# A decoder step on one core: six streams of constant matmuls through TensorE are given up

## What was changed

`keep_streaming` and its six calls are removed. Nothing else changes.

```diff
-def keep_streaming(nc, M, bank, n):
-    for _ in range(n):
-        nc.tensor.matmul(M["ps"][bank][:, 0:2 * P], const(M, "ident"), M["C"][:, 0:2 * P], start=True, stop=True)
...
             ahead.hide(nc, pe, M, 12, 16)
-        if layer:
-            keep_streaming(nc, M, 7, 5)
         pe.wait_ge(self.member_in, 1)
...
         last.then_inc(self.ranks, 1)
-        if layer:
-            keep_streaming(nc, M, 7, 3)
...
             over_list(pe, over_count(pe), over_expert, spread_scales)
-            if layer == 0:
-                keep_streaming(nc, M, 3, 3)
...
             turn_batches(NB // 2, NB)
-            keep_streaming(nc, M, 7, 4)
...
             turn_rows()
-            keep_streaming(nc, M, 7, 4)
             pe.wait_ge(w_in, 32)
             hide_rows()
...
                 if i == ROUNDS[-1]:
                     pe.wait_ge(cv_out, NSEQ)
-                    keep_streaming(nc, M, 7, 5)
                 if i >= 3:
                     turn_out(i - 3)
```

## What the kernel has to compute

```python
for layer in range(DEPTH):                       # DEPTH = 2
    if layer < N_A_LAYERS:                       # layer 0: causal pooling mixer
        h = h + pool_mix(ext, n_prev, pool_w[layer], pool_scale[layer])
    else:                                        # layer 1: native sparse attention
        ctx = build_shared_kv(h, ...)            # keys and values from the stream, plus paged past
        h = h + nsa_mix(xn, pos, ctx, w_qg[bi], q_norm[bi], w_o[bi])
    h = h + hmoe(rms_norm(h, norm_ffn[layer]), ...)   # 16 experts of width 512, two per token
```

## Baseline

| | |
|---|---|
| timed runs | 913.66, 921.92, 920.39 us, median 920.39 |
| the profiled execution's own time | 913.13 us |
| its span (first to last instruction) | 911.3 us |
| TensorE busy (matmuls) | 860.5 us, 94% of the span |
| VectorE, ScalarE, GpSimd busy | 339.0, 280.5, 31.5 us |
| mean granted clock of TensorE | 0.994 |

### One profiled run, no edit

One profiled execution on the slowest core, in us unless ns is written; L12 is line 12 of the kernel. 1 busy time (PEld: TensorE's weight loads), 2 busy tenths in 40 slices (PEclk: granted clock), 3 DMA queues, 4 the chain that ended last, 5 costly groups with the idle time before them and its releaser, 6 DMA issues. The chain is left out here.

```text
span 911.3 us, 14284 instructions
## 1 busy us (share of the span) xinstructions
PE 860.5 (94%) x5344; PEld 463.4 (51%) x5345; DVE 339.0 (37%) x1020; ACT 280.5 (31%) x621; POOL 31.5 (3%) x115
## 2 busy tenths in 40 slices
PE   4999999999999999999999997798999999999996
PEld 3778443354443444448866664555455344544333
DVE  2332222122222503247155564767645122322214
ACT  2131311131111311142367757766433111211101
POOL 0000000000000000003211110000000000000000
PEclk9999999999999999999999999999999999999999
DMA  9999999999999933436786765394174999999994
GB/s 296 323 382 410 374 421 422 421 421 421 421 420 425 406 107 157 201 137 239 274 285 237 244 231 187 108 420 174 47 287 167 421 422 420 424 420 421 422 418 169
DMA packets 69416, 287.08 MB, mean 315 GB/s; under 512 B 10512, under 2 KB 22160, under 8 KB 43991
## 3 DMA queue, kind: packets, MB, share of 16 engines
q1 hardware_dynamic: 67263, 281.78, 78.2%
q10 hardware_dynamic: 2080, 4.33, 1.4%
HBM read 279.07 MB, written 15.50 MB: 323 GB/s over the span
## 5 line engine op out<-in xcount | busy, mean ns | idle before, releaser
L1291 PE MATMUL bank<-arena 128*64 128x512 f32 x1024 | 223.4, 593 | 1.6 <-DMA arena<-in_gate_up_units 1.6
L1291 PEld LDWEIGHTS bank<-arena 128*64 128x64 f32 x1024 | 72.7, 137 | 148.1 <-issue 142.2
L1328 PE MATMUL bank<-arena,ffn_space 128*64 128x512 f32 x512 | 113.8, 596 | 1.5 <-DMA arena<-in_down_units 1.5
L1496 DVE TENSOR_TENSOR ffn_space<-ffn_space,bank 128x256 f32<-128x256 f32 x32 | 13.4, 420 | 202.2 <-ACT ffn_space L1418 202.2
L1418 ACT ACTIVATE ffn_space<-bank 128x256 f32<-128x256 f32 x32 | 12.3, 384 | 198.8 <-PE bank L1291 198.8
L1328 PEld LDWEIGHTS bank<-arena,ffn_space 128*64 128x64 f32 x512 | 35.6, 137 | 66.7 <-issue 65.6
L1510 DVE SCALAR_TENSOR_TENSOR moe_down_parts<-bank,ffn_space,moe_down_parts 128x512 fp32r<-128x512 f32 x32 | 24.0, 751 | 94.7 <-ACT moe_down_parts L1442 94.7
L1521 DVE TENSOR_TENSOR residual<-bank,residual 128x512 f32<-128x512 f32 (+1 forms) x96 | 58.8, 680 | 0.2 <-PE bank L1350 0.2
L301 PE MATMUL bank<-arena 128*128 128x256 f32 x192 | 45.5, 396 | 12.9 <-DMA arena<-in_pages_raw 12.1
L1350 PE MATMUL bank<-moe_down_parts,moe_scatter 128*128 128x512 f32 (+1 forms) x192 | 51.7, 406 | 0.0
L1442 ACT ACTIVATE moe_down_parts<-bank,ffn_space 128x512 fp32r<-128x512 f32 x32 | 22.0, 687 | 96.1 <-PE bank L1328 96.1
(11 more groups left out here) (392 smaller groups left out, 1073.9 us busy)
## 6 DMA issues: line engine op xcount, KB each, us to landing
arena<-in_gate_up_units SPq DMA_DIRECT2D x128, 1024.0 KB, 20.3
arena<-in_down_units SPq DMA_DIRECT2D x64, 1024.0 KB, 23.4
arena<-in_pages_raw SPq DMA_DIRECT2D x32, 256.0 KB, 4.1
arena<-in_pages_sel SPq DMA_DIRECT2D x32, 256.0 KB, 5.3
upper_b<-in_pages_sel SPq DMA_DIRECT2D x32, 256.0 KB, 5.3
out_new_win_sample<-in_state_win SPq DMA_DIRECT2D x1, 8064.0 KB
arena<-in_kv_columns SPq DMA_DIRECT2D x3, 2048.0 KB, 30.5
upper_b<-in_pages_raw SPq DMA_DIRECT2D x24, 256.0 KB, 5.4
```

The source lines that it names most:

```text
L1291: last = pe.matmul(ps[e % 2][g * CAP:(g + 1) * CAP, :], XS[:, k, x * CAP:(x + 1) * CAP], w[:, :, g, :], start=(k == 0), stop=(k == KD - 1))
L1328: last = pe.matmul(ps[3 + half][x * CAP:(x + 1) * CAP, :], HT[:, x, c, m * CAP:(m + 1) * CAP], RW[:, place_of(layer, n + x), c, half * 512 ...
L1496: V.tensor_tensor(HR[:, e % 2, :], SIL[:, e % 2, :], ps[e % 2][:, FH:], ALU.mult).then_inc(hid, 1)
```

## A guess before measuring

TensorE was taken as the engine to watch (94% of the span). Clock falls, +1.0 at A, +0.3 at B with C and +0.1 at D, sum to +1.4 us on the 920.4 us median: 921.8 us, range 913.5 to 926.

## On the chip

Change in run time: +0.49%.

The changed kernel takes 923.0 us (median of 20 executions, 913.32 to 924.76) against 919.18 us (911.68 to 922.63) of the kernel before on the same chip: ratio 1.0049, 95% interval 1.0026 to 1.0073. So it is slower by 0.5%, some 4.5 us by the ratio and 3.8 by the two medians.

The account below looks back on a forecast made before the run.

Parts of the forecast that it names:

- What runs on the chip: Of six streams given up in the text, four run on the chip, holding TensorE for 6.9 us in all.
- Direct cost of A, B and D: At these three streams' places other engines' work sets the end, so dropping them directly gains 0.
- A: Stream at the end of layer 0 (3 calls); a likely clock fall in 2.7 idle us: +1.0 us.
- B: Stream at the end of the projection (4 calls); direct gain 0, clock fall near certain in 3.9 idle us of 4.5.
- D: Stream in the last round of the samples (5 calls); likely clock fall, mostly hidden by VectorE and ScalarE: +0.1 us.
- B with C: Around turn_rows and hide_rows: a clock fall eats C's 1.0 us gain; +0.3 us, bounds -1.0 and +2.6.
- C: Stream between turn_rows and hide_rows (4 calls); dropping it gains 1.0 us at an unchanged clock.
- Rival 1: The clock does not fall, or falls once where hidden; C's 1.0 us stands: 919.4 us, chance 0.2.
- two readings: By the skill's rule falls come at A, B and D (+1.4 us); by the 1.95 us wait none (-1.0 us).
- Rival 2: Slow spells last or repeat behind A, B and D, 1.7 us each; two more make 4.8 us; chance 0.15.

Follow-up runs that it names:

- e1: Kernel before with only the stream at the end of layer 0 dropped: 922.40 us, ratio 1.0038.
- e6: Changed kernel with page numbers read ahead, so SyncE issues the raw pages earlier: 914.34 us, ratio 1.0027.
- e11: The changed kernel again, unedited, as control in a later job: 925.23 us, ratio 1.0093.
- e10: Changed kernel with the first sequence's raw pages issued only at the start of the samples' block, behind the weights: 914.07 us, ratio 0.9984.
- e8: Kernel before with ScalarE's issue of the compression weights moved behind the squares of the last tile: 914.27 us, ratio 1.0.
- e3: Kernel before with only the stream between turn_rows and hide_rows dropped: 920.62 us, ratio 1.0022.
- e2: Kernel before with only the stream at the end of the projection dropped: 914.36 us, ratio 0.9938.
- e5: Kernel before with page numbers read ahead, so SyncE issues the raw pages earlier: 912.28 us, ratio 0.9989.
- e7: Kernel before with pages issued earlier, the stream ahead of hide_rows dropped, streams put elsewhere, turn_late between two halves of hide: 919.34 us, ratio 1.0057.

## Looking back

### Why the prediction was right, and where its steps were not

The forecast was 921.8 us within 913.5 to 926.0, no change beyond 1% the likeliest; measured 923.0, +0.49%. The size was short: +1.4 us was forecast and about 4.5 measured, beyond its own range of +0.5 to +3.0. That the number came as near as 1.2 us is luck: the median of before read 919.18 with more runs, not 920.39, which took back part of what was missing.

- **What runs on the chip.** Right: four streams, no more; no record of the line is left.
- **Direct cost of A, B and D: 0.** Right in the end. The waits have the forecast releasers at A (2.69 us against 2.7) and B. B's wait was 1.58 us, not 2.5, because SyncE was earlier in this execution and ScalarE's last work (410.88 to 411.11) ended the block.
- **A, +1.0.** Right in size where it comes: of the six profiled kernels without A the clock fell in three (e1, e6, e11), and `turn_rows` of the projection then took 2.84 to 3.51 us for 1.94, 0.9 to 1.6 us. In after's profile it did not fall.
- **B with C, +0.3.** The step that failed. The start of `hide_rows` lay 0.30 us behind before, with +0.19 in the sum (415.85 against 415.66), but for another reason: ScalarE's second copy ended at 414.88 + 0.59 = 415.47, and the weights came at 415.9. From there on it was mis-sized: `hide_rows` itself lost 5.0 us and `hide` 1.7, beyond the upper bound of +2.6. The prediction let a fall behind B last 3.4 us, as both of before's did, and put the wait for the compression weights at nothing, though the kernel waits for them by name. That this wait, and not B's fall, makes the loss is what e10 against e11 shows.
- **D, +0.1.** Right: the distance is 5.65 us at D and 5.54 at the end. Five of the six profiled kernels without D show its fall. (Three that keep D fell there or shortly behind, too: e8 at 591, e3 at 596, e2 at 598 us.)
- **Rival 1 (no fall)** is out: five of the six profiled kernels without B fall there. Neither of the prediction's two readings held: with 3 of 6 at A and 5 of 6 at B and D, the falls come neither always nor never. **Rival 2 (spells last or repeat)** is what happened, at one place instead of several and with another cause: the clock stayed down not over the transposes but while TensorE ran `hide_rows`, behind an idle time. It had a chance of 0.15 and the price of 4.8 us, which is near the 4.5 measured, though it was counted from two more short spells and not from one of 13.7 us.
- **The spread of executions.** That falls of the clock set it fits the runs: over the 35 executions of before in the first job, a straight line through time against slow time (one less the mean clock, times twice the span) rises 0.52 us per slow us, from 911.25 us at a mean clock of 0.995 to 925.97 at 0.985. That before's upper executions are those with a slow `hide_rows` is likely by size (6.7 us) but wasn't shown: none of them was profiled.
- **Two slips of the working.** Half of the 1.4 us on top of 913.66 is 914.4, not 913.9; the range is not touched by it. And the clock fell behind the end not after 3.4 us without a matmul but after 4.0: the last matmuls end at 900.15 + 3.29 = 903.44, and the clock fell between 907.4 and 907.6.

```profile
900.15 3.29 PE L1350 MATMUL bank<-moe_down_parts,moe_scatter 128*128 128x512 f32 x12
```

### What to carry to other kernels

A stream of filler work is worth what runs behind it, at the clock that it finds, and also what arrives while it runs: before it is taken out, look up every transfer that lands under it. Here the repair was not the filler but the order of two transfers: with the pages moved behind the weights, the kernel without streams was level with before (ratio 0.9984, 0.9946 to 1.0022). Dropping such streams one at a time can point the wrong way: without B alone the kernel was faster, and without C alone its change was not clear of noise, though with C as the only stream it was level with before and without any it was 0.9% slower.

### What the runs showed of the hardware

Not expected was a clock that stayed at half speed under work without a gap: spells of 13.7 us (after, e1, e2, e5, e7) and 17.1 us (e3, e11) in which TensorE ran `hide_rows`; it rose again 2.5 to 5.0 us after `hide` had begun. The same `hide_rows` kept the full clock in all seven profiles in which TensorE had waited at most 0.88 us ahead of it. The Trainium skill, "TensorE: Matmul & The Clock Gate", Part 1, says that activity releases the throttle; in these spells TensorE was busy throughout (13.70 of 13.70 us in after) and the release did not come before `hide`; the measurement differs from the page here.

The same wait did not always bring a fall: 2.69 us at A passed at full clock in three profiles of six. And the two halves of the 2 MB of weights landed 4.8 and 6.9 us after their issue with no pages ahead of them (e10) and 7.9 and 10.6 us after it beside 2 MB of pages issued ahead on another queue (e7). The Trainium skill, "DMA: Bandwidth & Descriptors", "Rules for kernel authors", says that DMAs of different issuing engines run on the same 16 engines and interleave; these landing times agree.
